# Hybrid attention block on eight cores: forget gates one tick earlier, bias rows and masks ahead of weight panels, a mask buffer of its own

## The edit

The gates of each group, and with them the store of the bias rows, stand one tick earlier (`base[g] + 5`). In that tick SP issues first the store, then the bias loads and the mask load, and only then the other loads. The mask has memory of its own (it shared that of the keys and values of head group A), so the mask of group 0 is loaded at tick 2 with no wait. GpSimd's mask additions stand at the head of their tick, and two ticks ahead of the unit instead of one for all but the first pair of heads. The transposes `rt` 3 and 4 stand 2 and 4 ticks later. To make room, the small columns `y_...` share the memory of `stat_...`.

```diff
--- before.py
+++ after.py
@@ -234,16 +234,15 @@
             extra[first + 4].append(("nw", g))
         for b in range(4, 7):
             loads[b - 2].append(("st", b))
-        self.rt_at = {1: 1, base[0] + 4: 2, base[0] + 9: 3, base[0] + 12: 4}
-
-        self.gates_at = {base[g] + 6: g for g in range(NG)}
+        self.rt_at = {1: 1, base[0] + 4: 2, base[0] + 11: 3, base[0] + 16: 4}
+
+        self.gates_at = {base[g] + 5: g for g in range(NG)}
         for g in range(NG):
             extra[base[g] + 4].append(("fd", g))
-            loads[base[g] + 6].append(("nf", g))
-            loads[base[g] + 6 + 2 * (g == 0)].append(("mask", g))
+            loads[base[g] + 5 if g else 2].append(("mask", g))
         for u, (kind, g, p, s) in enumerate(self.units):
             if kind == "b" and s == (1 if g < NG // 2 else 0):
-                extra[at[u] - 1].append(("mk", u))
+                extra[at[u] - (2 if p else 1)].insert(0, ("mk", u))
 
         self.LATE = [3, 4, 2]
         NLATE = DT * len(self.LATE)
@@ -261,8 +260,11 @@
             kind, g = self.units[u][0:2]
             when = at[u - 3] + 1 if u >= 3 else 0
             if kind == "b":
-                when = max(when, base[g] + 6)
+                when = max(when, base[g] + 5)
             loads[when].append(("bias", u))
+        for g in range(NG):
+            first = [item for item in loads[base[g] + 5] if item[0] in ("bias", "mask")]
+            loads[base[g] + 5] = [("nf", g)] + first + [item for item in loads[base[g] + 5] if item not in first]
 
         self.EARLY_Y = [2, 3, 0]
         self.yt_at = {base[3] + 14 + i: i for i in range(3)}
@@ -387,7 +389,7 @@
     k_a = at("k_a", [P, 2, OWN + P], F32R)
     v_a = at("v_a", [P, 3, KVA, 2 * HD], F32R)
     late = at("late_sum", [P, D], offset=a_at)
-    mask = at("mask", [P, GROUP], offset=a_at + D * 4)
+    mask = at("mask", [P, GROUP])
     halves = at("halves", [P, HD])
     upto = at("upto", [P, P])
     nf_sb = at("forget_bias", [HB * 4, P])
@@ -401,7 +403,7 @@
     ss, var, rstd, rt, neg_half, more_half = (at("stat_" + n, [P, 16]) for n in ("sum", "var", "rstd", "tmp", "neg_half", "more_half"))
     least, m_neg, diff, alpha, dn, den = (at("at_" + n, [P, NU, 2]) for n in ("least", "max_neg", "diff", "alpha", "den", "den_run"))
     rden = at("at_inv", [P, NU, 2])
-    y_ss, y_var, y_rstd, y_rt, y_neg_half, y_more_half = (at("y_" + n, [P, 4]) for n in ("sum", "var", "rstd", "tmp", "neg_half", "more_half"))
+    y_ss, y_var, y_rstd, y_rt, y_neg_half, y_more_half = (t[:, 0:4] for t in (ss, var, rstd, rt, neg_half, more_half))
     group_y = lambda i: y[:, plan.EARLY_Y[i] // 2, plan.EARLY_Y[i] % 2 * WA:(plan.EARLY_Y[i] % 2 + 1) * WA]
 
     def y_rows(i):
@@ -700,8 +702,6 @@
                     g = item[1]
                     if g:
                         sp.wait_ge(E["masked"], 4 * g)
-                    else:
-                        sp.wait_ge(E["p_done"], plan.first_piece[8])
                     sp.dma_start(mask[:, :], d["masks"][g]).then_inc(E["mask_in"], 16)
                 elif item[0] == "late_in":
                     load_late(item[1])
```

## The computation

```python
h = rms_norm(x, g_norm_mix) * (1.0 + scale_a) + shift_a
qa, ka, va, qb, kb, vb, f_logit = split(h @ w_in)
log_f = log_sigmoid(f_logit + b_forget)
ya = swa_sink_attention(qa, ka, va, sinks, slopes)      # head group A, window of 128
# head group B, 8 heads of 64: F = cumsum(log_f); for t >= s
#   s[t, s] = q_t . k_s / 8 + F[t] - F[s];  p = softmax(s);  out = p @ v
yb = forgetting_attention(qb, kb, vb, log_f)
y = concat(rms_norm(ya, g_grp_a), rms_norm(yb, g_grp_b))
x = x + gate_a * (y @ w_out)
h = rms_norm(x, g_norm_ffn) * (1.0 + scale_f) + shift_f
g, u = split(h @ w_gate_up)
x = x + gate_f * ((silu(g) * u) @ w_down)
return rms_norm(x, g_final)
```

## Baseline

| | |
|---|---|
| time, median of 3 runs | 653.27 us (652.2 to 666.29) |
| profiled execution, its own time | 654.64 us |
| span of its slowest core (core 0) | 652.9 us |
| spans of the 8 cores | 640.4 (core 5) to 652.9 us |
| granted clock of TensorE, mean, core 0 / core 5 | 0.947 / 0.955 |
| busy, core 0: PE / DVE / ACT / POOL | 588.8 / 408.5 / 326.0 / 242.9 us |

### Profiler output for the unedited kernel

The page is one execution under the profiler, slowest core; times in us unless marked ns, Lnnn a source line. Parts: engine busy times, 40 slices in busy tenths (PEclk is TensorE's granted clock), DMA queues, the critical chain, the costliest instruction groups (busy, mean ns, idle before and its releaser), DMA issues. The chain is left out here.

```text
span 652.9 us, 10138 instructions; the slowest of 8 cores (640.4 to 652.9 us)
## 1 busy us (share of the span) xinstructions
PE 588.8 (90%) x3717; PEld 531.8 (81%) x3717; DVE 408.5 (63%) x841; ACT 326.0 (50%) x610; POOL 242.9 (37%) x173
## 2 busy tenths in 40 slices
PE   3398978987999999999979999598999999999995
PEld 2398877877898889988878898487899999987884
DVE  1796597753589499576856346755646666554435
ACT  3135667776675566456444334546544443354301
POOL 1264440474797757857274445208000000000000
PEclk9685898998899999899998999899999999999998
DMA  7999648466777777715352352097745766568101
GB/s 223 337 316 321 186 162 260 146 168 222 242 207 258 232 274 211 226 66 180 98 194 97 103 198 106 0 292 226 256 158 179 244 226 193 164 231 338 41 2 64
DMA packets 46695, 124.79 MB, mean 191 GB/s; under 512 B 3710, under 2 KB 23606, under 8 KB 45494
## 3 DMA queue, kind: packets, MB, share of 16 engines
q1 hardware_dynamic: 46646, 124.15, 58.1%
HBM read 123.02 MB, written 1.11 MB: 190 GB/s over the span
## 5 line engine op out<-in xcount | busy, mean ns | idle before, releaser
L732 POOL TENSOR_TENSOR w_lo<-w_raw,w_hi 128x512 fp32r<-128x512 f32 (+1 forms) x64 | 87.8, 1399 | 117.5 <-ACT w_hi L1056 117.5
L1959 DVE TENSOR_TENSOR o_lo<-o_raw,o_hi 128x3072 fp32r<-128x3072 f32 (+2 forms) x22 | 67.4, 3064 | 34.1 <-ACT o_hi L1861 34.1
L85 PE MATMUL o_bank<-o_hi,in_t_hi 128*128 128x384 f32 (+1 forms) x256 | 84.5, 330 | 3.7 <-DVE in_t_lo L2004 3.0
L87 PE MATMUL o_bank<-o_hi,in_t_lo 128*128 128x384 f32 (+1 forms) x256 | 82.4, 322 | 0.0
L86 PE MATMUL o_bank<-o_lo,in_t_hi 128*128 128x384 f32 (+1 forms) x256 | 82.3, 322 | 0.0
L85 PE MATMUL p_acc<-w_hi,h_halves 128*128 128x264 f32 (+1 forms) x256 | 77.7, 304 | 2.7 <-DVE v_b L1538 2.7
L1861 ACT ACTIVATE o_hi<-o_raw 128x3072 fp32r<-128x3072 f32 (+2 forms) x24 | 61.3, 2557 | 29.2 <-PE o_bank L87 24.7
L87 PE MATMUL p_acc<-w_hi,h_halves 128*128 128x264 f32 (+1 forms) x256 | 74.7, 292 | 0.0
L86 PE MATMUL p_acc<-w_lo,h_halves 128*128 128x264 f32 (+1 forms) x256 | 74.5, 291 | 0.0
L85 PE MATMUL p_acc<-h_halves,w_hi 128*128 128x512 f32 (+1 forms) x184 | 66.2, 360 | 0.3 <-DVE y L1427 0.3
L86 PE MATMUL p_acc<-h_halves,w_hi 128*128 128x512 f32 (+1 forms) x184 | 62.9, 342 | 0.0
(11 more groups left out here) (240 smaller groups left out, 1428.1 us busy)
## 6 DMA issues: line engine op xcount, KB each, us to landing
o_raw<-in_w_gate_up SPq DMA_DIRECT2D x12, 1536.0 KB, 9.0
w_raw<-in_w_pan SPq DMA_DIRECT2D x24, 512.0 KB, 4.5
bias<-nf_rows SPq DMA_DIRECT2D x24, 512.0 KB, 7.1
tokens<-in_w_ada SPq DMA_DIRECT2D x24, 512.0 KB, 6.4
o_raw<-in_w_down SPq DMA_DIRECT2D x7, 1536.0 KB, 7.9
ada<-in_w_ada_mix SPq DMA_DIRECT2D x16, 512.0 KB, 14.4
tokens<-in_x_tok SPq DMA_DIRECT2D x15, 512.0 KB, 8.8
x_half<-in_x_half SPq DMA_DIRECT2D x7, 1024.0 KB, 8.5
```

The lines of the kernel that those rows point to most:

```text
L85: nc.tensor.matmul(out, a_hi, b_hi, start=first, stop=False)
L87: return nc.tensor.matmul(out, a_lo, b_hi, start=False, stop=last)
L732: last = nc.gpsimd.tensor_tensor(w_lo[:, slot, rows, 0:w], raw_part(n)[:, rows, :], f32(w_hi[:, slot, rows, 0:w]), ALU.subtract)
L1959: nc.vector.tensor_sub(lo, whole, f32(hi)).then_inc(w_lo, 1)
```

## A guess before measuring

TensorE was taken to bound the first stage; about 10 us (130 to 170 us) and 6 us (342 us) make 16, less a fifth: 653.3 - 12.8 = 640.5 us, range 632 to 650.

## Timing with the edit

New time over old: 1.0204, so slower.

| | before | after |
|---|---|---|
| median | 658.63 us (4 runs, 652.2 to 666.29) | 667.12 us (4 runs, 663.89 to 668.83) |
| ratio after / before | | 1.0204, 95% interval 1.0133 to 1.0274 |
| span of the slowest core in the trace | 652.9 us | 665.3 us (core 5) |
| spans of the 8 cores | 640.4 to 652.9 us | 647.4 to 665.3 us |
| granted clock of PE, slowest core | 0.947 | 0.908 |

Forecast were 640.5 us, and 632 to 650. One thing is needed to read the ratio, which is not that of the two medians: it sets three executions of the changed kernel, in which two or four cores had a mean granted clock of 0.90 to 0.92 (as in the fourth), against the two quick ones of the kernel before (652.2 and 653.27 us), though the kernel before has such cores too, in 30 of 54 further executions, and where no core of either kernel has them the change costs 0.58% and not 2%.

A forecast was written before the change was run, and what follows sets the result against it.

The forecast's parts named there:

- Step 1: 130 to 170 us: earlier gates, bias rows and mask end TensorE's waits; about 10 us back on the slow cores.
- Step 2: Near 342 us: late mask addition goes ahead of a panel's low parts; about 6 of 7 us come back.
- Step 3: Near 160 us: norm transposes stand 4 ticks later, where input is ready, against a wait of 3.67 us.
- Step 4: Whole kernel: the change gives no engine more work; no size given.
- The case for slower: Four groups: weight panels queue behind the store, TensorE waits 2 to 3 us each, clock falls; about 667 us, chance 0.05.

## Afterwards

### Why the prediction was wrong

**The main cause.** The change makes the kernel slower, because it puts the store of the bias rows, and with it three bias loads of 512 KB, ahead of two weight panels and two token tiles in one in-order queue of transfers. On one core the queue goes on at the same time as before (123.71 and 124.22 us), but the panels are issued 3.5 us later and the token tiles 3.8 us later, behind the bias loads. ScalarE then waits 5.5 to 9.2 us near 140 us, on all eight cores, for a token tile that was there in time before; VectorE waits for ScalarE, and TensorE for VectorE, 2.3 to 6.4 us. With only the store, the bias loads and the masks of the later groups put back to their old place the kernel took 0.9989 of the time before; the whole change took 1.0058 beside it on the same chip. That is 0.7%, 4.5 us by the ratios and 3.7 us by the medians, and it is all of the loss that belongs to the change. The late transfers eat what the rest of the change gains in the same stretch: TensorE's waits between 130 and 175 us add up, on the mean of eight cores, to 4.4 us before, to 2.1 us with the old place, and to 4.2 and 4.7 us in two traces of the whole change.

Token tiles 12 and 13 alone ahead of the store gave 1.0028 (1.001 to 1.0045), panels 6 and 7 alone 1.0027 (0.9998 to 1.0057): each time the other pair came late, so both matter, but the intervals overlap the 1.0032 to 1.0084 of the whole change, and how much belongs to each is not shown. Nor is it shown how much comes from the later issue and how much from the bias loads, which move at the same time.

**The rest of the measured 2.04% is not the change's.** In each of the four executions behind that number a pair of cores or more had a mean granted clock of 0.90 to 0.92; the trace of one of them shows why, some 160 us at 0.81 on its slowest core. The kernel before has such cores in 30 of 54 executions, the changed one in 3 of 12 when it was timed a second time. What sets it off was not tried; the runs show only that it comes without the change.

**Step 1, "on the slow cores about 10 us is to be had between 130 and 170 us": wrong.** The prediction laid two waits of TensorE there, 2.73 and 3.67 us, to biases and masks that came late for VectorE. Both were real: the mask's wait of 4.00 us is gone after the change, and on no core does VectorE wait there over 1 us for a bias. But the time did not come, as a late transfer stood in the same stretch. ScalarE waited for a token tile (tile 14), on the late cores the longest:

| core | 0 | 1 | 2 | 3 | 4 | 5 | 6 | 7 |
|---|---|---|---|---|---|---|---|---|
| ScalarE's wait for tile 14, near 150 us, before, us | 4.2 | 1.2 | 4.7 | 0.6 | 3.1 | 0.9 | 2.0 | 3.9 |
| span, before, us | 652.9 | 647.2 | 651.1 | 642.6 | 650.7 | 640.4 | 644.8 | 651.7 |
| its wait for tile 12, near 140 us, after, us | 7.5 | 6.8 | 8.2 | 7.3 | 5.9 | 9.2 | 5.5 | 8.9 |

All cores with over 3 us of it took 650.7 us or more. That does not make it the one cause of their lateness: the same four cores had the late bias, with TensorE's wait of 1.9 to 2.7 us near 144 us, and with only masks and norm transposes changed one core waits 4.3 us for tokens and still ends at 643.1 us. But VectorE's longest wait in that stretch on the slowest core, 7.35 us in front of `v_b` for ScalarE, had already shown a chain that ends at a transfer, and the sum has no term for it. With the masks and norm transposes changed and everything else as before the kernel took 0.9981 (0.995 to 1.0012) of the time before, where the prediction had 0.98 from both its stretches together; the slowest core gained 1.4 us.

**Step 2, "of the 7 us lost near 342 us, 6 come back": wrong.** GpSimd's order was changed, not its work. Before, VectorE stood 5.92 us in front of the last mask addition there, and TensorE 3.83 us behind VectorE. GpSimd before, core 5:

```profile
316.27 6.24 POOL L732 TENSOR_TENSOR w_lo<-w_raw,w_hi 128x528 fp32r<-128x528 f32 x4 [2.99 <-ACT w_hi L1056]
322.47 2.52 POOL L774 TENSOR_TENSOR bias<-bias,mask 128x512 f32<-128x512 f32 x2
324.95 2.50 POOL L763 TENSOR_TENSOR h_halves<-x_half,h_halves 128x512 fp32r<-128x512 f32 x2
329.65 3.53 POOL L732 TENSOR_TENSOR w_lo<-w_raw,w_hi 128x512 fp32r<-128x512 f32 x2 [2.20 <-ACT w_hi L1056]
333.13 2.53 POOL L763 TENSOR_TENSOR h_halves<-x_half,h_halves 128x512 fp32r<-128x512 f32 x2
```

and after, core 2:

```profile
330.79 4.52 POOL L774 TENSOR_TENSOR bias<-bias,mask 128x512 f32<-128x512 f32 x2
335.27 2.55 POOL L763 TENSOR_TENSOR h_halves<-x_half,h_halves 128x512 fp32r<-128x512 f32 x2
337.77 3.52 POOL L732 TENSOR_TENSOR w_lo<-w_raw,w_hi 128x512 fp32r<-128x512 f32 x2
341.25 2.48 POOL L763 TENSOR_TENSOR h_halves<-x_half,h_halves 128x512 fp32r<-128x512 f32 x2
```

From the start of the mask addition to the end of the last low part of x it takes 13.2 us before (322.47 to 335.66) and 12.9 us after (330.79 to 343.73), and TensorE's next value job begins 0.1 us behind that end, at 343.82. The wait was handed on, from VectorE's bias to TensorE's operand, 4.38 us long. With that one mask addition left out, in the kernel with only the masks and norm transposes changed, it fell to 2.1 us on every core and the ratio from 0.9981 to 0.994, so GpSimd sets at least 2.3 us of it. The 3.6 us of clock that were added to this wait did not come either: on the core shown after, the granted clock between 320 and 360 us rose from 0.91 to 0.96, with the wait no shorter. With only masks and norm transposes changed it was 0.96 on seven cores, where before seven had 0.91, and the time was the same.

**Step 3, the norm transposes 4 ticks down end the wait of 3.67 us: right,** but TensorE met the next wait in the same stretch (2.5 to 3.6 us near 152 us on four cores, with only masks and norm transposes changed), so the time did not follow.

**Step 4, "no engine gets more work": right** by the busy times (DVE 408.5 and 408.0 us, ACT 326.0 and 327.2, POOL 242.9 and 244.4). The queue of transfers, which is no engine of the page's first part, was left out of the sum: it was put at nothing, and it cost the 0.7% above.

**The case for slower** named the store's trip ahead of the panels, 2 to 3 us in each of four groups. The mechanism is the one that was measured, with token tiles late beside the panels. Its size was not: the traces show the new wait in group 0, where token tiles share the queue, 2.3 to 6.4 us of TensorE's time in place of 8 to 12 us in four groups. That it arrived at 667 us, beside 667.12, is chance, since most of the distance is the clock's. It was given 5%, though the trace before showed that transfers were already late in that stretch.

### What to carry to other kernels

Before an item is moved up in an in-order queue, look at what moves up with it, at how much later all that then stands behind is issued, and at who needs that; an early place for one item is a late place for all that follows. Follow a wait back until it reaches a transfer or an engine that is busy without gaps, and compare cores: a wait that the latest core has and the earliest lacks is the one to test first. Putting one item of a busy in-order engine ahead only changes who waits for it, unless the work behind it can slip.

### What was unexpected in the hardware

**A third level of the clock, on two cores of a die.** Cores 5 and 6 of the changed kernel, both of the same die, same stretch:

```profile
270.00:345.00 75.00, 74.97 (x475) 67.51 (x475) 45.77 (x128) 35.16 (x75) 40.96 (x32) 0.81 0.40 127
```

```profile
270.00:345.00 75.00, 69.72 (x491) 62.40 (x491) 52.09 (x135) 40.41 (x93) 47.53 (x34) 0.97 0.39 125
```

Core 5 is granted 0.81 of full speed, steadily and between the 1.2 and the 2.4 GHz of its two usual levels, while PE is busy 74.97 of 75 us. No wait precedes it (PE is busy 20.00 of 20 us ahead of 220 us, at 1.00), and it ends near 381 us with PE still busy. Core 4 shows the same at the same time. On the other die it comes in pairs too, and at other times: cores 0 and 1 have it until 230 us, and cores 2 and 3 between 600 and 650 us, where core 4 has 1.00. The Trainium skill ("TensorE: Matmul & The Clock Gate", Part 1) tells of a peak-current limiter that takes a whole die to 13/16 of the clock, which is 0.81. The trace agrees on the level, and differs on the reach: cores 6 and 7 of that die stay at or near full clock.

**GpSimd and VectorE slow each other.** The mask addition near 323 us took 2.52 us (two halves) in the kernel before, where VectorE stood idle for it. Put ahead of the low parts it takes 4.52 us, since VectorE now works beside it, and a late accumulation of VectorE in that place takes 2.33 us where it takes 1.28 us alone:

```profile
329.60 2.33 DVE L1565 SCALAR_TENSOR_TENSOR late_sum<-tokens,c_act,late_sum 128x1024 f32<-128x1024 f32 x1
```

So 2 us of what the earlier place gave were lost to the overlap itself. The Trainium skill ("SBUF — State Buffer", "SBUF: two separate sides") says that GpSimd and a VectorE instruction with two SBUF inputs take the same pair of ports in turns, each for a whole instruction. The trace agrees: line 1565 reads two tensors from SBUF, and both sides lengthen, VectorE's instruction by 1.05 us and GpSimd's two together by 2.0 us.
